# Encoder block: attention bias added by VectorE, softmax normalised by GpSimd, v scaled once by rows

**Trace summary.** One profiled execution on the slowest core, in us unless ns is written; L12 is line 12 of the kernel. 1 busy time (PEld: TensorE's weight loads), 2 busy tenths in 40 slices (PEclk: granted clock), 3 DMA queues, 4 the chain that ended last, 5 costly groups with the idle time before them and its releaser, 6 DMA issues.

```text
span 1421.6 us, 22027 instructions; the slowest of 8 cores (1419.0 to 1421.6 us)
## 1 busy us (share of the span) xinstructions
PE 1382.5 (97%) x8580; PEld 805.3 (57%) x8580; DVE 672.7 (47%) x1014; ACT 315.3 (22%) x573; POOL 119.3 (8%) x195
## 2 busy tenths in 40 slices
PE   5999999999999999999999999999999999999995
PEld 3666666666666655554455554445555445555475
DVE  4656777766533344433234444224344323444366
ACT  4613444442333311110001111001111001111231
POOL 1100000000010000000000000000000000100232
PEclk9999999999999999999999999999999999999997
DMA  9793332323964554444435443426444343940024
GB/s 222 193 149 58 61 54 53 60 52 68 242 139 80 95 92 74 75 74 71 73 65 101 77 76 59 81 42 115 75 75 75 70 78 65 166 89 16 0 84 155
DMA packets 34501, 126.15 MB, mean 89 GB/s; under 512 B 3936, under 2 KB 4064, under 8 KB 32352
## 3 DMA queue, kind: packets, MB, share of 16 engines
q0 software_dynamic: 23360, 97.30, 40.5%
q1 hardware_dynamic: 11040, 27.44, 5.8%
HBM read 213.63 MB, written 8.39 MB: 156 GB/s over the span
## 4 chain that ended last, share of the span: by engine, by line
PE 90%; DVE 4%; issue 2%; DMA 2%; ACT 1%; SPq 0%; POOL 0%; DVEq 0%; ACTq 0%; POOLq 0%
PE ps L614 22%; PE ps L634 21%; PE ps L654 16%; PE ps L490 14%; PE ps L550 8%; PE ps L689 3%; DVE arena L1062 1%; DMA arena<-xA 1%; PE ps L466 1%; PE ps L538 1%; PE ps L525 1%; PE ps L455 1%; DMA arena<-w_kv 1%; PE ps L511 1%; PE ps L509 1%
## 5 line engine op out<-in xcount | busy, mean ns | idle before, releaser
L614 PE MATMUL ps<-arena 128*128 128x342 bf16 x2112 | 317.3, 308 | 0.0
L634 PE MATMUL ps<-arena 128*128 128x512 bf16 x1408 | 315.5, 380 | 0.0
L614 PEld LDWEIGHTS ps<-arena 128*128 128x128 bf16 x2112 | 205.9, 97 | 110.5
L490 PE MATMUL ps<-arena 128*128 128x342 bf16 (+1 forms) x1536 | 237.0, 309 | 0.1
L634 PEld LDWEIGHTS ps<-arena 128*128 128x128 bf16 x1408 | 137.9, 98 | 164.4 <-issue 0.2
L654 PE MATMUL ps<-arena 128*128 128x512 bf16 x1056 | 228.4, 379 | 0.0
L832 ACT ACTIVATE arena<-arena 128x1024 f32<-128x1024 f32 x44 | 54.6, 1241 | 607.4 <-DVE arena L1034 607.4
L490 PEld LDWEIGHTS ps<-arena 128*128 128x128 bf16 x1536 | 145.6, 97 | 68.1 <-issue 0.4
L654 PEld LDWEIGHTS ps<-arena 128*128 128x128 bf16 x1056 | 103.3, 98 | 124.6
L1034 DVE TENSOR_TENSOR arena<-ps,arena 128x1026 f32<-128x1026 f32 x44 | 54.0, 1227 | 207.8 <-PE ps L614 207.6
L1057 DVE TENSOR_TENSOR arena<-ps,arena 128x512 f32<-128x512 f32 x96 | 66.4, 692 | 156.8 <-PE ps L654 156.6
(11 more groups left out here) (92 smaller groups left out, 917.6 us busy)
## 6 DMA issues: line engine op xcount, KB each, us to landing
arena<-w_gate POOLq DMA_DIRECT2D x44, 512.0 KB, 6.1
arena<-w_up POOLq DMA_DIRECT2D x44, 512.0 KB, 6.2
arena<-w_down POOLq DMA_DIRECT2D x16, 1408.0 KB, 12.5
arena<-w_in POOLq DMA_DIRECT2D x32, 512.0 KB, 6.2
arena<-xT SPq DMA_DIRECT2D x16, 513.0 KB, 20.0
arena<-w_out POOLq DMA_DIRECT2D x16, 512.0 KB, 6.6
arena<-xB SPq DMA_DIRECT2D x16, 321.0 KB, 15.0
arena<-xA SPq DMA_DIRECT2D x16, 320.0 KB, 15.4
```

What stands on the lines that cost most here:

```text
L490: ins = e.matmul(ps[:, bk * 512:bk * 512 + n], lhsT=m.wob[:, (b + 4) % 8, kc, :], rhs=m.h1T[:, kc, c0:c0 + n], start=(kc == 0), stop=(kc = ...
L614: ins = e.matmul(ps[:, (GATE_BANK + k) * 512:(GATE_BANK + k) * 512 + SEG], lhsT=m.gub[:, sl, kc, :], rhs=m.h2T[:, kc, SEG * k:SEG * (k + 1 ...
L634: ins = e.matmul(ps[:, off:off + w], lhsT=m.gub[:, sl, kc, :], rhs=m.h2T[:, kc, cc:cc + w], start=(kc == 0), stop=(kc == 15))
```

**Starting point.**

| | before |
|---|---|
| measured, median of 3 | 1426.9 us (1425.11 to 1427.76) |
| profiled execution: its time, its span on the slowest core | 1422.69 us, 1421.6 us |
| busy share of the span: PE, DVE, ACT, POOL | 97%, 47%, 22%, 8% |
| busy in 200 to 250 us (attention beside the convolution's projections): PE, DVE, ACT, POOL | 48.76, 36.39, 20.69, 2.69 us |
| busy in 350 to 400 us (behind the attention): PE, DVE, ACT, POOL | 48.34, 27.19, 16.15, 3.16 us |
| granted TensorE clock, 100 to 450 us | 1.00 |
| chain that ended last | PE 90%, DVE 4%, issue 2%, DMA 2%, ACT 1% |

**Computes.**

```python
def layer(x):                                   # D_MODEL 2048, 8 query heads, 2 key/value heads of 128
    h = rms_norm(x, attn_norm_w)
    q, k, v, gate_b, gate_c, u = split(h @ w_in)
    scores = einsum(q, k) * 128 ** -0.5         # blocks of 128 queries, 3 key blocks each
    scores = where(valid, scores - slope[head] * abs(rel), -1e30)      # valid: |rel| <= 128, inside the sequence
    probs = softmax(concat([scores, sink]))[..., :-1]
    attn = einsum(probs, v)
    conv = gate_b * dwconv3(gate_c * u)
    x = x + concat(rms_norm(attn), rms_norm(conv)) @ w_out
    h = rms_norm(x, ffn_norm_w)
    x = x + (silu(dwconv3(h @ w_gate)) * (h @ w_up)) @ w_down
    return rms_norm(x, final_norm_w)
```

**Change tried.**

- The bias is no longer a matmul. VectorE adds it (bf16) to the scores out of PSUM and writes fp32 scores to SBUF; minimum and exp read them there, with the sink's column. The next scores wait for that addition and no longer for exp.
- The normalised product moves from VectorE to GpSimd, between its weight loads; VectorE keeps the reciprocal. The product no longer holds `r1bc`.
- v is written out of PSUM as fp32 (`vraw`) and scaled once, by ScalarE, with one scale for each partition (token). VectorE makes those scales from `r1bc` by a product with the identity and a sum.
- The copy of the transposed probabilities moves from VectorE to ScalarE. In a step ScalarE now does this copy, then the values' outputs, then exp; before, exp was ahead of the values' outputs.

```diff
 pool_program
-    for i in range(4, 36):
+    def probabilities(n):
+        hq, i, nq = att(n)
+        e.wait_ge(s.rcp, n + 1)
+        if n >= 3:
+            e.wait_ge(s.t_mm, n - 2)
+        e.tensor_scalar_mul(out=m.pn[n % 3][0:nq, :], in0=m.pf[n % 2][0:nq, 0:384],
+                            scalar1=m.st[0:nq, ST_RCP + n % 3:ST_RCP + n % 3 + 1]).then_inc(s.pn, 1)
+
+    for i in range(4, 12):
         load_win(i)
...
-    for dc in range(16):
+    for x in range(3, NSEG + 1):
+        if x % 3 == 0:
+            i = 11 + x // 3
+            if i < 36:
+                load_win(i)
+            else:
+                load_wo(i - 36)
+        if 0 <= x - AO - 1 < NATT:
+            probabilities(x - AO - 1)
+    for dc in range(8, 16):
         load_wo(dc)
 pe_program, scores(n)
         if n >= 2:
-            e.wait_ge(s.s_exp, n - 1)
+            e.wait_ge(s.sadd, n - 1)
-        e.matmul(ps[0:nq, bk * 512:bk * 512 + 384], lhsT=m.qT[:, hq, c0:c0 + nq], rhs=m.kT[:, hq // 4, k0:k0 + 384],
-                 start=True, stop=False)
-        ins = e.matmul(ps[0:nq, bk * 512:bk * 512 + 384], lhsT=m.ident[0:nq, 0:nq], rhs=m.biasT[0:nq, hq, :],
-                       start=False, stop=i not in edge)
+        ins = e.matmul(ps[0:nq, bk * 512:bk * 512 + 384], lhsT=m.qT[:, hq, c0:c0 + nq], rhs=m.kT[:, hq // 4, k0:k0 + 384],
+                       start=True, stop=i not in edge)
 act_program
+    def v_scaled():
+        e.wait_ge(s.diag, 4)
+        for j in range(11):
+            nk = 128 if j < 10 else 2
+            ins = e.activation(out=m.vtok[0:nk, j, :], in_=m.vraw[0:nk, j, :], func=AF.Copy, scale=st[0:nk, ST_R1 + j:ST_R1 + j + 1])
+        ins.then_inc(s.vn, 1)
+    def turned_out(n):
+        hq, i, nq = att(n)
+        e.wait_ge(s.t_mm, n + 1)
+        if n >= 2:
+            e.wait_ge(s.pv_mm, n - 1)
+        e.activation(out=m.pt[n % 2][:, :, 0:nq], in_=m.psb(6)[:, 0:3, 0:nq], func=AF.Copy).then_inc(s.ptc, 1)
...
     for x in range(NSEG + 1):
+        if x == AO - 2:
+            v_scaled()
+        if 0 <= x - AO - 3 < NATT:
+            turned_out(x - AO - 3)
+        if 0 <= x - AO - 4 < NATT:
+            values_out(x - AO - 4)
         if 0 <= x - AO < NATT:
             exp_scores(x - AO)
-        if 0 <= x - AO - 4 < NATT:
-            values_out(x - AO - 4)
 dve_program, score_min(n)
+        e.tensor_tensor(out=sb[0:nq, 0:384], in0=ps[0:nq, c0:c0 + 384], in1=m.biasT[0:nq, hq, :], op=ALU.add).then_inc(s.sadd, 1)
...
-        e.tensor_scalar(out=m.junk[0:nq, :], in0=ps[0:nq, c0:c0 + 385], scalar1=1.0, scalar2=None, op0=ALU.mult, op1=ALU.min,
+        e.wait_ge(s.sadd, n + 1)
+        e.tensor_scalar(out=m.junk[0:nq, :], in0=sb[0:nq, :], scalar1=1.0, scalar2=None, op0=ALU.mult, op1=ALU.min,
                         accum_out=st[0:nq, ST_MIN + n % 3:ST_MIN + n % 3 + 1]).then_inc(s.smin, 1)
...
-        e.scalar_tensor_tensor(out=m.pn[n % 3][0:nq, 0:nk], in0=m.pf[n % 2][0:nq, 0:nk], scalar=r, in1=m.r1bc[0:nq, k0:k0 + nk],
-                               op0=ALU.mult, op1=ALU.mult).then_inc(s.pn, 1)
+    def token_scales():
+        r = st[:, ST_R1:ST_R1 + 10]
+        e.wait_ge(s.d_id, 16)
+        e.wait_ge(s.kn, 2)
+        e.tensor_tensor(out=m.diag, in0=m.r1bc[:, 0:1280].rearrange("p (a b) -> p a b", a=10, b=128),
+                        in1=m.ident.unsqueeze(1).to_broadcast([128, 10, 128]), op=ALU.mult).then_inc(s.diag, 1)
+        e.tensor_tensor(out=m.diag2[0:2, :], in0=m.r1bc[0:2, 1280:1282], in1=m.ident[0:2, 0:2], op=ALU.mult).then_inc(s.diag, 1)
+        e.wait_ge(s.diag, 2)
+        e.tensor_reduce(out=r, in_=m.diag, axis=mybir.AxisListType.X, op=ALU.add).then_inc(s.diag, 1)
+        e.tensor_reduce(out=st[0:2, ST_R1 + 10:ST_R1 + 11], in_=m.diag2[0:2, :], axis=mybir.AxisListType.X, op=ALU.add).then_inc(s.diag, 1)
...
+        if x == 5:
+            token_scales()
         if 0 <= x - AO < NATT:
             score_min(x - AO)
-        if 0 <= x - AO - 3 < NATT:
-            turned_out(x - AO - 3)
         if 0 <= x - AO - 1 < NATT:
-            probabilities(x - AO - 1)
+            reciprocal(x - AO - 1)
```

More of the change, by code:

```diff
@@ L39 @@
 RSTDBC = SQ + 16416
+SBUF = RSTDBC + 5120
+assert SBUF + 3080 <= RSTDBC + 8208
 R1BC = RSTDBC + 8208
@@ L42 @@
 KRAW = SQ
-assert KRAW + 10256 <= R1BC
+VRAW = KRAW + 10256
+assert VRAW + 11264 <= R1BC
 NXB = 12
@@ L91 @@
 P_FW1, P_FW2, P_FB = P_FW0 + 44, P_FW0 + 88, P_FW0 + 132
-ST_MIN, ST_DEN, ST_RCP, ST_NSINK = 0, 3, 6, 9
+ST_MIN, ST_DEN, ST_RCP, ST_NSINK, ST_R1 = 0, 3, 6, 9, 17
 P_W2, P_WF, P_W1 = P_FB + 44, P_FB + 60, P_FB + 76
@@ L164, in __init__ @@
         self.vtok = cv(VTOK, [11, 256], BF16)
+        self.vraw = cv(VRAW, [11, 256], F32)
+        self.diag = cv(KRAW, [10, 128], F32)
+        self.diag2 = cv(KRAW + 5120, [2], F32)
         self.sq = cv(SQ, [8, NQ], BF16)
@@ L178, in __init__ @@
         self.pf = [cv(PBUF, [385], F32), cv(PBUF + 1540, [385], F32)]
+        self.sb = [cv(SBUF, [385], F32), cv(SBUF + 1540, [385], F32)]
         self.pn = [cv(PN + 768 * i, [384], BF16) for i in range(3)]
@@ L260, in __init__ @@
         self.kn = s("kn")
+        self.diag = s("diag")
+        self.vn = s("vn")
         self.nsink = s("nsink")
@@ L265, in __init__ @@
         self.s_mm = s("s_mm")
+        self.sadd = s("sadd")
         self.smin = s("smin")
@@ L501, in scores @@
             e.wait_ge(s.d_id, 16)
-            e.wait_ge(s.d_bt, 16)
             e.wait_ge(s.d_km, 16)
@@ L531, in mix_values @@
         g = hq // 4
+        if n == 0:
+            e.wait_ge(s.vn, 1)
         e.wait_ge(s.ptc, n + 1)
@@ L747, in exp_scores @@
             e.wait_ge(s.pn, n - 1)
-        src = ps[0:nq, (4 + n % 2) * 512:(4 + n % 2) * 512 + 385]
-        e.activation(out=m.pf[n % 2][0:nq, :], in_=src, func=AF.Exp, scale=-1.0,
+        e.activation(out=m.pf[n % 2][0:nq, :], in_=m.sb[n % 2][0:nq, :], func=AF.Exp, scale=-1.0,
                      bias=st[0:nq, ST_MIN + n % 3:ST_MIN + n % 3 + 1],
                      accum_out=st[0:nq, ST_DEN + n % 3:ST_DEN + n % 3 + 1]).then_inc(s.s_exp, 1)
+    def turned_out(n):
[4 more added lines that the diff above has]
+        e.activation(out=m.pt[n % 2][:, :, 0:nq], in_=m.psb(6)[:, 0:3, 0:nq], func=AF.Copy).then_inc(s.ptc, 1)
     def values_out(n):
@@ L883, in v_out @@
         j0, nj = VT[sg][0], len(VT[sg])
-        e.tensor_copy(out=m.vtok[:, j0:j0 + 4, :].rearrange("p a b -> p (a b)"), in_=ps[:, 4 * 512:6 * 512]).then_inc(s.vout, 1)
-        e.tensor_copy(out=m.vtok[:, j0 + 4:j0 + nj, :].rearrange("p a b -> p (a b)"),
+        e.tensor_copy(out=m.vraw[:, j0:j0 + 4, :].rearrange("p a b -> p (a b)"), in_=ps[:, 4 * 512:6 * 512]).then_inc(s.vout, 1)
+        e.tensor_copy(out=m.vraw[:, j0 + 4:j0 + nj, :].rearrange("p a b -> p (a b)"),
                       in_=ps[:, 6 * 512:6 * 512 + 256 * (nj - 4)]).then_inc(s.vout, 1)
@@ L916, in score_min @@
         c0 = (4 + n % 2) * 512
+        sb = m.sb[n % 2]
+        if n == 0:
+            e.wait_ge(s.d_bt, 16)
+            e.wait_ge(s.nsink, 1)
         e.wait_ge(s.s_mm, n + 1)
+        if n >= 2:
+            e.wait_ge(s.s_exp, n - 1)
         if i <= 2:
-            if n == 0:
-                e.wait_ge(s.nsink, 1)
-            e.tensor_copy(out=ps[:, c0 + 384:c0 + 385], in_=st[:, ST_NSINK + hq:ST_NSINK + hq + 1]).then_inc(s.sinkc, 1)
+            e.tensor_copy(out=sb[:, 384:385], in_=st[:, ST_NSINK + hq:ST_NSINK + hq + 1]).then_inc(s.sinkc, 1)
@@ L922, in score_min @@
+        e.tensor_tensor(out=sb[0:nq, 0:384], in0=ps[0:nq, c0:c0 + 384], in1=m.biasT[0:nq, hq, :], op=ALU.add).then_inc(s.sadd, 1)
+        if i <= 2:
             e.wait_ge(s.sinkc, 2 * hq + i)
-        if n >= 1:
-            e.wait_ge(s.smin, n)
-        if n >= 3:
-            e.wait_ge(s.s_exp, n - 2)
-        e.tensor_scalar(out=m.junk[0:nq, :], in0=ps[0:nq, c0:c0 + 385], scalar1=1.0, scalar2=None, op0=ALU.mult, op1=ALU.min,
-                        accum_out=st[0:nq, ST_MIN + n % 3:ST_MIN + n % 3 + 1]).then_inc(s.smin, 1)
@@ new lines, in score_min, with reciprocal @@
+        e.tensor_scalar(out=m.junk[0:nq, :], in0=sb[0:nq, :], scalar1=1.0, scalar2=None, op0=ALU.mult, op1=ALU.min,
+                        accum_out=st[0:nq, ST_MIN + n % 3:ST_MIN + n % 3 + 1]).then_inc(s.smin, 1)
+    def reciprocal(n):
+        hq, i, nq = att(n)
+        e.wait_ge(s.s_exp, n + 1)
+        if n >= 3:
+            e.wait_ge(s.pn, n - 2)
+        e.reciprocal(out=st[0:nq, ST_RCP + n % 3:ST_RCP + n % 3 + 1], in_=st[0:nq, ST_DEN + n % 3:ST_DEN + n % 3 + 1]).then_inc(s.rcp, 1)
+    def token_scales():
[8 more added lines that the diff above has]
+        e.tensor_reduce(out=st[0:2, ST_R1 + 10:ST_R1 + 11], in_=m.diag2[0:2, :], axis=mybir.AxisListType.X, op=ALU.add).then_inc(s.diag, 1)
```

**Predicted.** TensorE, busy for 97% of the span, was taken to bound each core. From 1427 us, 72 bias matmuls at 0.16 us take off 11.5 us, with its 3.8 us of waits unchanged: 1415.5 us, range 1411.5 to 1420.5.

**Effect.** New time over old: 0.9918, so faster.

The changed kernel takes 1414.59 us (1412.47 to 1415.09, 4 runs) where the kernel before took 1426.01 us in the same comparison: ratio 0.9918, 95% interval 0.9902 to 0.9935, so about 11.7 us less. The forecast was 1415.5 us.

The account below looks back on a forecast made before the run.

Parts of the forecast that it names:

- keep their size: TensorE's 3.8 us of waits for ScalarE's value copies: expected unchanged, old waits removed but new ones arising.
- The matmul at 0.16 us and not at 0.32: TensorE, attention: each of 72 bias matmuls removed saves its 0.16 us start distance, not its 0.32 us duration; 11.5 us.
- TensorE's old waits go: TensorE, attention: ScalarE's value copies now come ahead of exp, which removes the old waits, 3.8 us.
- one wait of about 0.6 us in nine steps: TensorE, attention: exp about 0.6 us later; convolution outputs behind it delay the next transposed copy once in nine steps.
- ScalarE's added work: ScalarE, attention: gains about 0.35 us for each tile and stays under 2.3 us in a step of 2.9.
- well inside the two steps: GpSimd's product, about 0.88 us a tile (1.176 us for 512 columns, scaled to 384), fits between exp and transpose.
- VectorE less loaded: VectorE, each tile: loses the 0.60 us product and 0.33 us copy, gains an addition of about 0.56 us.
- v scaled ahead of the first tile: Before attention: about 3 us more on VectorE, 4 to 5 us on ScalarE, inside the slack of four PSUM banks.
- The other side: GpSimd, sharing memory access with VectorE, takes over 3 us a tile, pacing 72 steps at 3.2 us: 1443 us; slower: 0.06.

**Why the prediction was right.**

The time was right, 1415.5 us forecast and 1414.59 measured. The cause stated for it, that the gain is the bias matmuls at their issue distance while TensorE's waits keep their size, is what the runs show. Behind "keep their size" stand two effects, 5.3 us of old waits gone and 5.1 us of new ones. The prediction named both, but that they came out so nearly equal is partly luck, since it missed one of the two new waits and put the other too high.

**The ledger.** One attention tile is begun in each step of the loop, so the 72 score matmuls bound 71 steps. "The moves" are the product on GpSimd, the transposed copy and the values' outputs on ScalarE ahead of exp, and v scaled once. From the first to the last of them, by the traces of the slowest cores:

| step | 71 steps, us | difference |
|---|---|---|
| kernel before | 226.26 | |
| moves made, bias matmul kept | 220.93 | -5.33 |
| bias matmul left out as well, no addition (the bias isn't applied) | 209.36 | -11.57 |
| VectorE's addition put in: the changed kernel | 214.50 | +5.14 |

The measured ratios to the kernel before say the same within their intervals: 0.9959, 0.9876 and 0.9918. The main cause of the gain is the matmul taken off TensorE: 72 times 0.163 us, 11.7 us. All of it arrives when the moves are made. In the kernel before, with no move made, leaving the matmul out was worth only 7.1 us of the 71 steps (1417.99 us, ratio 0.9949), because TensorE's waits for ScalarE's value copies doubled from 3.8 to 7.6 us.

**The matmul at 0.16 us and not at 0.32.** The prediction took the distance between the starts of successive matmuls (96.65, 96.81, 96.97 us) and not the 0.32 us that each is shown for, and reckoned 11.5 us. With the moves made, taking the matmul out shortened a step by 0.163 us, and the ratio to the kernel before fell from 0.9959 to 0.9876, which is 11.8 us. The Trainium skill, page "TensorE: Matmul & The Clock Gate", section "Back-to-back issue gap", gives an isolated single matmul's gap of columns / 2.4 + 2.5 ns, by which an estimate for 384 columns is 162.5 ns; the 0.163 us measured agree with it. The same section says that this formula counts too much at many columns in a real stream of weight loads and matmuls; that isn't seen here at 384 columns.

**TensorE's old waits go.** The prediction said that values copied out ahead of exp remove the old waits. The moves with the bias matmul kept left no wait: 1419.74 us, ratio 0.9959. The wait rows put them at 3.8 us; in the steps they were 5.3. Which of the moves does it, the new order or the lighter VectorE, was not separated. What the order is worth in the changed kernel is known: with exp ahead of both of ScalarE's copies it took 1434.48 us, about 20 us more than with exp last.

**New waits of the same size come.** The prediction expected one wait of about 0.6 us in nine steps, since exp comes 0.6 us later and the convolution's outputs behind it push the next transposed copy. That wait is there, in the third step of the convolution's group of nine (3.52 us where 3.11 is free of waits), with 0.4 us. The timeline of the changed kernel shows ScalarE's convolution outputs (L811), the copy (L790) and the transposes that waited for it:
```profile
244.87 0.56 ACT L811 ACTIVATE arena<-arena 128x342 bf16<-128x342 f32 x1
...
245.34 0.47 ACT L790 ACTIVATE arena<-ps 128x384 bf16<-128x384 bf16 x1
...
245.95 0.33 PE L549 MATMUL ps<-arena 128*128 128x128 bf16 x3 [0.22 <-ACT arena L790]
```
A second of 0.4 us in the group's first step was not foreseen; so the sum of the waits, 5.1 us, met the old one by two terms instead of one. With the moves kept and no bias added by any engine, both were gone and the kernel took 1405.94 us: it is the addition on VectorE, 0.55 us with its detour through SBUF, that brings them. ScalarE's added work was put too low as well: its copy of the transposed was reckoned at 0.35 us a tile and took 0.444 us.

**The step that failed: GpSimd "well inside the two steps".** The prediction scaled a 512-column product of 1.176 us to 0.88 us and saw no wait for it. The product measured 1.24 us alone and 2.07 us beside the convolution's last tap (VectorE's product over 1026 columns), and TensorE did wait for it, 0.4 us in the group's first step. The same timeline, at a group's end: reciprocal, last tap, product, and the transposes that need it, in the next group's first step:
```profile
236.56 0.16 DVE L981 RECIPROCAL arena<-arena 128x1 f32<-128x1 f32 x1
236.63 1.27 DVE L1001 SCALAR_TENSOR_TENSOR arena<-arena 128x1026 f32<-128x1026 f32 x1
...
236.94 2.07 POOL L412 TENSOR_SCALAR arena<-arena 128x384 bf16<-128x384 f32 x1 [3.29 <-DVE arena L981]
...
239.27 0.33 PE L549 MATMUL ps<-arena 128*128 128x128 bf16 x3 [0.16 <-issue]
```
The product ended at 239.01 us. The transposes were due at about 239.05 us, 0.42 us behind their score matmul at 238.63 us as in such steps without a wait, and began at 239.27 us; the row names no releaser, so the wait is tied to the product by a run of its own. With the reciprocal put ahead of addition and minimum the product ran at 1.245 us in the mean and that wait was gone (3.58 to 3.20 us), yet the kernel stayed at 1413.16 us (0.9932 against 0.9918), for the wait behind the convolution's outputs grew by 0.5 us (3.52 to 4.06 us). The slow pass alone makes no wait: with the moves and no addition it lasted up to 2.07 us too (1.35 us in the mean), but the product began 2.7 us ahead of the next step's score matmul instead of 1.7, and TensorE waited for nothing. It takes the late start behind the addition as well.

**VectorE less loaded.** Right, 165.1 to 140.0 us over the stage, and it had to be: the addition in the bias matmul's place, with product and copy left on VectorE, took 1438.33 us, ratio 1.0093. An average hid the limit there: VectorE was busy for 73% of the time beside the convolution (36.4 of 50 us), but the steps about the taps, at the group's end, had no room.

**v scaled ahead of the first tile.** The prediction put about 3 us on VectorE and 4 to 5 us on ScalarE and expected no wait. Right: 1.48 and 1.49 us on VectorE, 4.50 us on ScalarE, and no wait of TensorE there.

**The other side.** The rival was a GpSimd that takes over 3 us a tile and paces the steps at 3.2 us. It did not come about: GpSimd was busy for 113.3 of the 231.5 us, and its slow passes are two in nine steps. The rival's price was also too high. It set 3.2 us against 2.98, the length of a step without extra work or waits, where the mean step of the kernel before was 3.19 us (226.26 / 71); by that mean, an estimate, 72 steps at 3.2 us would have come out within a few us of the kernel before and not 16 us above it.

**What to carry to other kernels.**

Price what leaves a saturated engine by the distance between starts, and then ask of each recurring wait what it will meet when that engine comes earlier: here the same 11.6 us of TensorE work was worth 7.3 us in the old order (ratio 0.9949) and all of it with the moves made (ratio 0.9959 to 0.9876, 11.8 us). In an engine that works in program order put what the bottleneck waits for (PSUM copies) ahead of what waits for the longest chain (exp); here that was about 20 us. A freed wait that moves to the next place in the period is no gain, so look at the whole period and not at one wait.

**What the runs showed of the hardware.**

- **GpSimd and VectorE share SBUF access.** GpSimd's product of 384 fp32 columns took 1.24 us, but 2.07 us when VectorE's last tap, with two SBUF inputs, ran beside the first 0.96 us of it, and 2.00 us when the row scale, also with two, ran beside 0.89 us. In the first case it ended 1.11 us behind the end of the tap, so it did hardly anything meanwhile. The Trainium skill, "GPSIMD Engine Reference", section "Specifications", names this contention for VectorE instructions with two SBUF inputs; the rows agree. Beside VectorE's addition, which has one input in PSUM, and beside the minimum, which has one tensor input, it stayed at 1.23 to 1.24 us.
- **A wait of 2.1 us can cost TensorE's clock as well.** With exp first, the granted clock fell from 1.00 to 0.50 (1.2 GHz) at such a wait in two of six groups, and the segment behind the first of them took 4.16 us instead of 2.49; at the same wait in the other four the clock stayed at 1.00. Single waits of 0.2 to 1.1 us left it at 1.00 for the whole stage (before, after, and with the reciprocal first). The Trainium skill, "TensorE: Matmul & The Clock Gate", section "What's actually happening", names these two levels.
- **A wait row is less than the wait.** In the kernel before, 12 waits shown as 3.8 us were 5.3 us in the steps, since a matmul's shown end lies up to 0.17 us behind the next one's earliest start.
